# Hybrid decoder layer, fp32 on 8 cores: token-major input, all weight remainders on VectorE, a compact bias table, down products two groups behind

## The diff under test

The input comes token-major (`x2`: own and halo rows) and TensorE transposes it; the row norms are sums on VectorE. Keys, values and the halo's pool input are products of whole fp32 numbers from the raw pieces, and of the halo's tokens only the last 32 enter the pool input (four 32-row strips of TensorE, two channel tiles each). Scores and attended values are whole fp32 too. The bias comes as one table of distances (0.5 MB for 1 MB), and GpSimd masks it into its two halves; the gains come as single rows that GpSimd broadcasts. All remainders are on VectorE. The raw ring has 18 slots. The down products of a group follow two groups later, and the last group's are whole fp32, with no split. The FFN pieces are 0.5 MB, as before.

```diff
+PIECES = [("kv", i, 1, 512) for i in range(4)]
+PIECES += [("q", i, 1, 1024) for i in range(4)]
...
+PIECES += [("out", i, 1, 1024) for i in range(8)]
+LAG = 2
 for _g in range(GROUPS):
-    PIECES += [("gate_up", 4 * _g + i, COLS) for i in range(4)]
-    if _g:
-        PIECES += [("down", FF_TILES * (_g - 1) + c, COLS) for c in range(FF_TILES)]
-PIECES += [("down", FF_TILES * (GROUPS - 1) + c, COLS) for c in range(FF_TILES)]
...
+    PIECES += [("gate_up", 4 * _g + i, 1, 1024) for i in range(4)]
+    if _g >= LAG:
+        PIECES += [("down", 2 * (_g - LAG) + c, 1, 1024) for c in range(FF_TILES)]
+PIECES += [("down", 2 * (GROUPS - 2) + c, 1, 1024) for c in range(FF_TILES)]
+PIECES += [("last", h, 1, 1024) for h in range(2)]
...
+WHOLE = ("kv", "last")
+RAW, RING = 18, 8
...
-RAW, RING = 15, 8
-LO_BY_POOL = tuple(sorted(
-    [PIECE[("out", i)] for i in (0, 2, 4, 6)] + [FIRST_FFN + 1, FIRST_FFN + 4]
-    + list(range(FIRST_FFN + 8, len(PIECES) - 3, 6))))
...
             def load_piece(n):
-                if n >= RAW:
-                    await_lo(sp, n - RAW)
-                sp.dma_start(raw[:, n % RAW, 0:PIECES[n][2]], source(n)).then_inc(raw_in[n % RAW], 16)
...
-            for i in range(4):
-                sp.dma_start(x_raw[:, 2 * i:2 * i + 2, :].rearrange("p k t -> p (k t)"), xt[i]).then_inc(x_in[i], 16)
-                if i == 0:
-                    sp.dma_start(sm[:, :], small).then_inc(small_in, 16)
...
-            sp.dma_start(cst[:, :], consts).then_inc(const_in, 16)
+                for m in held_before(lambda m: True, RAW_AT, RAW, n):
+                    if m == PIECE[("kv", 3)]:
+                        sp.wait_ge(kv_full, 2)
+                    elif PIECES[m][0] == "kv":
+                        sp.wait_ge(kv_used, PIECES[m][1] + 1)
+                    else:
+                        sp.wait_ge(lo_done, SPLIT_RANK[m] + 1)
+                        if PIECES[m][0] == "u":
+                            sp.wait_ge(near_used, 1)
+                sp.dma_start(whole(n), source(n).rearrange("p (a b) -> p a b", a=PIECES[n][2])).then_inc(
+                    raw_in[raw_slot(n)], 16)
+            for h in range(2):
+                sp.dma_start(x_own[:, HALF * h:HALF * h + HALF], x2[OWN][:, HALF * h:HALF * h + HALF]).then_inc(x_in[h], 16)
+            load_piece(PIECE[("kv", 0)])
+            load_piece(PIECE[("kv", 1)])
+            sp.dma_start(x_halo[:, :], x2[HALO]).then_inc(halo_in, 16)
+            load_piece(PIECE[("kv", 2)])
+            load_piece(PIECE[("kv", 3)])
+            load_piece(PIECE[("q", 0)])
+            load_piece(PIECE[("q", 1)])
+            sp.dma_start(near_bias, bias_table).then_inc(bias_in, 16)
+            load_piece(PIECE[("q", 2)])
...
+            sp.dma_start(row_scale, rows[:, 0:POOL_WIDTH]).then_inc(scale_in, 16)
+            sp.dma_start(wp[:, :, :], w_pool).then_inc(wp_in, 16)
...
-            sp.wait_ge(sums_full, 1)
-            sp.dma_start(bias, bias_rows).then_inc(bias_in, 16)
...
         def _(pool):
-            def low(n):
-                low_piece(pool, nc.gpsimd.tensor_tensor, n, lo_by_pool)
-            nc.gpsimd.memset(vv[:, :, :, :].bitcast(F32), 0.0).then_inc(zeros_ready, 1)
+            nc.gpsimd.memset(mix_t[:, HI, 0:3, :].bitcast(F32), 0.0).then_inc(zeros_ready, 1)
+            pool.wait_ge(bias_in, 16)
+            pool.wait_ge(meant, 2)
+            nc.gpsimd.affine_select(bias[:, :, CUR, :], near_bias, [[0, HEADS], [-1, TOK]], ALU.is_ge, MASKED, base=0,
+                                    channel_multiplier=1)
+            nc.gpsimd.affine_select(bias[:, :, PREV, :], near_bias, [[0, HEADS], [1, TOK]], ALU.is_gt, MASKED, base=0,
+                                    channel_multiplier=-1).then_inc(table_ready, 1)
+            pool.wait_ge(first_in, 16)
+            pool.wait_ge(table_ready, 1)
+            nc.gpsimd.tensor_scalar(bias[:, :, PREV, :], bias[:, :, PREV, :], before, None, ALU.add).then_inc(bias_ready, 1)
+            pool.wait_ge(scale_in, 16)
+            nc.gpsimd.partition_broadcast(scale_b[:, :, :].rearrange("p g t -> p (g t)"), row_scale).then_inc(scale_ready, 1)
             pool.wait_ge(wp_in, 16)
-            pool.wait_ge(scale_in, 16)
-            nc.gpsimd.tensor_tensor(wp[:, :, :], wp[:, :, :], scale_b[:, :].rearrange("p (g d) -> p g d", g=POOL_GROUPS),
-                                    ALU.mult).then_inc(wp_scaled, 1)
-            for n in LO_BY_POOL:
-                low(n)
+            pool.wait_ge(scale_ready, 1)
+            nc.gpsimd.tensor_tensor(wp[:, :, :], wp[:, :, :], scale_b[:, :, :], ALU.mult).then_inc(wp_ready, 1)
+            pool.wait_ge(g_mix_in, 16)
+            nc.gpsimd.partition_broadcast(g_mix[:, :], row_mix).then_inc(g_mix_ready, 1)
+            pool.wait_ge(g_last_in, 16)
+            pool.wait_ge(logits_ready, HEADS)
+            nc.gpsimd.partition_broadcast(g_last, row_last).then_inc(g_last_ready, 1)
...
             def high(n):
-                act.wait_ge(raw_in[n % RAW], 16 * (n // RAW + 1))
-                if n >= RING:
-                    await_used(act, n - RING)
-                nc.scalar.copy(part(n, HI), raw[:, n % RAW, 0:PIECES[n][2]]).then_inc(hi_by_act, 1)
+                await_landed(act, n)
+                for m in held_before(lambda m: PIECES[m][0] not in WHOLE, SPLIT_AT, RING, n):
+                    await_used(act, m)
+                nc.scalar.copy(half(n, HI), whole(n)).then_inc(hi_done, 1)
...
+            def by_channels(b):
+                act.wait_ge(xt_full, 2 * b + 1)
+                for k in range(4):
+                    nc.scalar.activation(x_t[:, b, k, :], ps[:, (BANK_XT, BANK_XTH)[b][0], P * k:P * k + P], ACT.Copy,
+                                         scale=g_pre_mix[:, k:k + 1]).then_inc(xt_by_act, 1)
...
             def low(n):
-                if n not in LO_BY_POOL:
-                    low_piece(dve, nc.vector.tensor_tensor, n, lo_by_dve)
...
+            def mean_square(b, x):
+                nc.vector.tensor_tensor_reduce(out=scrap, in0=x, in1=x, scale=1.0 / D, scalar=eps_col, op0=ALU.mult,
+                                               op1=ALU.add, accum_out=x_mean[:, b:b + 1]).then_inc(meant, 1)
+            def by_channels(b):
+                dve.wait_ge(xt_full, 2 * b + 2)
+                nc.vector.tensor_tensor(x_t[:, b, 4:8, :],
+                                        ps[:, (BANK_XT, BANK_XTH)[b][1], :].rearrange("p (k t) -> p k t", k=4),
+                                        g_pre_mix[:, 4:8].unsqueeze(2).broadcast_to([P, 4, TOK]), ALU.mult).then_inc(xt_by_dve, 1)
...
+            for b in (OWN, HALO):
+                dve.wait_ge(kv_full, b + 1)
+                nc.vector.tensor_scalar(kv_tok[:, b, :], ps[:, BANK_KV[b], 0:4 * HEAD_DIM], rs_of[b], None,
+                                        ALU.mult).then_inc(kv_ready, 1)
...
+            def biased_logits(u):
+                for i in range(SLOTS_PER_UNIT):
+                    slot = SLOTS_PER_UNIT * u + i
+                    dve.wait_ge(scores_full, u + 1)
+                    nc.vector.tensor_tensor_reduce(
+                        out=logits[:, slot, :], in0=ps[:, BANK_SCORES[u][i % 2], 256 * (i // 2):256 * (i // 2) + 256],
+                        in1=bias[:, slot, :, :].rearrange("p b k -> p (b k)"), scale=-1.0, scalar=neg_sinks[:, slot:slot + 1],
+                        op0=ALU.add, op1=ALU.min, accum_out=stat[:, u, 0, i:i + 1]).then_inc(logits_ready, 1)
...
-            dve.wait_ge(bias_in, 16)
-            for slot in range(HEADS):
-                biased_logits(slot)
-                if slot >= 2 and slot % 2 == 0:
-                    negated_max(slot - 1)
+            dve.wait_ge(bias_ready, 1)
+            biased_logits(0)
+            sink_logits(0)
             low(PIECE[("u", 3)])
-            negated_max(HEADS - 1)
+            biased_logits(1)
+            sink_logits(1)
             normalise(0)
-            await_used(dve, PIECE[("u", 3)])
-            nc.vector.tensor_scalar(u_tok[:, HALO, :], ps[:, BANK_U[HALO], :], rs_of[HALO], None, ALU.mult).then_inc(u_halo_ready, 1)
+            dve.wait_ge(near_used, 1)
+            dve.wait_ge(near_ready, 1)
+            nc.vector.tensor_scalar(u_tok[:, HALO, :], ps[:, BANK_U[HALO], :], rs_near, None, ALU.mult).then_inc(u_near_ready, 1)
...
-            rest = list(range(FIRST_FFN + 8, len(PIECES)))
-            for g in range(GROUPS):
-                hidden(g)
-                for _ in range(2):
-                    if rest:
-                        low(rest.pop(0))
-                hidden_lo(g)
-                for _ in range(4):
-                    if rest:
-                        low(rest.pop(0))
...
+            for at, n in enumerate(FFN_PIECES):
+                what, i, _, _ = PIECES[n]
+                if what == "gate_up" and i % 4 == 3:
+                    hidden(i // 4)
+                if what == "gate_up" and i % 4 == 1 and i > 1:
+                    hidden_lo(i // 4 - 1)
```

(150 more changed lines are left out.)

733 lines of the change are left out of this document (325 added, 408 removed).

## The computation

```python
def reference(x, g_pre_mix, w_in, w_pool, pool_scale, rel_bias, sinks, w_out,
              g_post_mix, g_pre_ffn, w_gate, w_up, w_down, g_post_ffn):
    # x (1, 1024, 1024) float32; 8 query heads and 2 kv heads of 64; d_ff 2816
    h = rmsnorm(x, g_pre_mix)
    proj = h @ w_in                        # 1024 x 1280: u 512, q 512, k 128, v 128
    u, q, k, v = split(proj)
    # 4 channel groups, trailing means over 2/4/8/16 tokens minus the token, a 128x128 product each
    pool_out = multiscale_pool(u, w_pool, pool_scale)
    # window of 128 tokens: each block of 128 queries sees the previous and its own block of keys,
    # plus a bias by distance (32 buckets) and a learned sink in the denominator
    attn_out = sliding_window_attention(q, k, v, rel_bias, sinks)
    x = x + rmsnorm(concat(pool_out, attn_out) @ w_out, g_post_mix)
    h = rmsnorm(x, g_pre_ffn)
    f = (silu(h @ w_gate) * (h @ w_up)) @ w_down
    return x + rmsnorm(f, g_post_ffn)
```

## Baseline

| | |
|---|---|
| time, median of 3 runs | 181.92 us (180.98 to 183.11) |
| span of the profiled execution (slowest core) | 180.6 us (cores: 177.1 to 180.6) |
| PE (TensorE matmul) busy | 159.3 us, 88% |
| DVE (VectorE) busy | 142.5 us, 79% |
| ACT (ScalarE) busy | 119.6 us, 66% |
| POOL (GpSimd) busy | 47.0 us, 26% |
| moved by DMA | 49.34 MB, 273 GB/s in the mean |
| remainders on DVE (L215) | x70, 106.6 us, mean 1561 ns |
| remainders on POOL (L215) | x16, 43.9 us, mean 2746 ns |
| high parts on ACT (L284) | x86, 84.0 us, mean 1028 ns |

### One profiled run, no edit

The page is one execution under the profiler, slowest core; times in us unless marked ns, Lnnn a source line. Parts: engine busy times, 40 slices in busy tenths (PEclk is TensorE's granted clock), DMA queues, the critical chain, the costliest instruction groups (busy, mean ns, idle before and its releaser), DMA issues.

```text
span 180.6 us, 2193 instructions; the slowest of 8 cores (177.1 to 180.6 us)
## 1 busy us (share of the span) xinstructions
PE 159.3 (88%) x762; PEld 131.4 (73%) x762; DVE 142.5 (79%) x177; ACT 119.6 (66%) x184; POOL 47.0 (26%) x22
## 2 busy tenths in 40 slices
PE   6678793979779999599999969999999999999970
PEld 6676791668559988568878858888888888888750
DVE  0476007274999899998899999999999999997724
ACT  3478045325767996499698929595967769596560
POOL 2000000040050699024505230514234150505000
PEclk9999755799999999969999999999999999999996
DMA  6899939999999999984998999999999999993003
GB/s 118 192 309 302 334 124 290 254 290 285 373 336 318 339 388 284 259 306 131 311 288 260 365 280 337 350 329 338 338 329 325 302 322 329 314 344 123 0 0 116
DMA packets 14411, 49.34 MB, mean 273 GB/s; under 512 B 1728, under 2 KB 1728, under 8 KB 14272
## 3 DMA queue, kind: packets, MB, share of 16 engines
q1 hardware_dynamic: 14400, 49.20, 86.0%
HBM read 48.67 MB, written 0.52 MB: 272 GB/s over the span
## 4 chain that ended last, share of the span: by engine, by line
PE 41%; DVE 24%; DMA 17%; ACT 8%; issue 5%; SPq 3%; DVEq 0%; ACTq 0%
DVE split L215 16%; PE ps L638 11%; PE ps L639 10%; PE ps L640 10%; DMA raw<-w_down 10%; DMA cst<-consts 6%; ACT split L284 6%; PE ps L682 3%; SPq L229 2%; DVE x_raw L490 2%; DVE stat L500 1%; PE ps L740 1%; PE ps L816 1%; SPq L232 1%; PE ps L795 1%
## 5 line engine op out<-in xcount | busy, mean ns | idle before, releaser
L215 DVE TENSOR_TENSOR split<-raw,split 128x1024 fp32r<-128x1024 f32 (+1 forms) x70 | 106.6, 1561 | 9.0 <-ACT split L284 7.5
L284 ACT CAST split<-raw 128x1024 fp32r<-128x1024 f32 (+1 forms) x86 | 84.0, 1028 | 3.3 <-DMA raw<-w_kv 2.1
L215 POOL TENSOR_TENSOR split<-raw,split 128x1024 fp32r<-128x1024 f32 x16 | 43.9, 2746 | 84.3 <-ACT split L284 84.3
L638 PE MATMUL ps<-split,attn 128*128 128x512 f32 x88 | 36.1, 410 | 0.0
L639 PE MATMUL ps<-split,attn 128*128 128x512 f32 x88 | 35.0, 397 | 0.0
L640 PE MATMUL ps<-split,attn 128*128 128x512 f32 x88 | 34.9, 397 | 0.0
L638 PE MATMUL ps<-split,xg 128*128 128x512 f32 (+1 forms) x40 | 15.9, 398 | 8.8 <-DVE split L215 8.8
L640 PEld LDWEIGHTS ps<-split,attn 128*128 128x128 f32 x88 | 16.9, 193 | 3.8
L638 PEld LDWEIGHTS ps<-split,attn 128*128 128x128 f32 x88 | 16.9, 192 | 3.5 <-issue 0.2
L639 PEld LDWEIGHTS ps<-split,attn 128*128 128x128 f32 x88 | 17.0, 193 | 3.3
L415 ACT CAST q_parts<-ps 128x256 fp32r<-128x256 f32 x11 | 4.1, 373 | 20.8 <-PE ps L816 20.8
(11 more groups left out here) (102 smaller groups left out, 185.5 us busy)
## 6 DMA issues: line engine op xcount, KB each, us to landing
raw<-w_gate_up SPq DMA_DIRECT2D x44, 512.0 KB, 11.6
raw<-w_down SPq DMA_DIRECT2D x22, 512.0 KB, 11.1
raw<-w_out SPq DMA_DIRECT2D x8, 512.0 KB, 14.3
raw<-w_q SPq DMA_DIRECT2D x4, 512.0 KB, 10.0
raw<-w_u SPq DMA_DIRECT2D x4, 512.0 KB, 14.6
x_raw<-xt SPq DMA_DIRECT2D x4, 256.0 KB, 6.3
raw<-w_kv SPq DMA_DIRECT2D x4, 256.0 KB, 6.8
squares<-bias_rows SPq DMA_DIRECT2D x1, 1024.0 KB, 6.5
```

Of the source, the lines that this page charges most:

```text
L215: subtract(part(n, LO), raw[:, n % RAW, 0:PIECES[n][2]], part(n, HI).bitcast(F32), ALU.subtract).then_inc(done, 1)
L284: nc.scalar.copy(part(n, HI), raw[:, n % RAW, 0:PIECES[n][2]]).then_inc(hi_by_act, 1)
L638: nc.tensor.matmul(to, x[HI], w[HI], start=start, stop=False)
```

## A guess before measuring

It took a chain of latencies to bound the kernel ahead of the FFN, then TensorE with DMA busy too. 182 - 12 (front) - 2 (stalls) + 1 (last products) + 1 (loads) is 170; 2 for the clock: 168 us, range 161 to 177.

## Timing with the edit

The edit cost 5.2% of the run time.

| | before | after |
|---|---|---|
| time, median | 182.51 us (180.98 to 184.6) | 191.57 us (190.03 to 192.43) |
| ratio | | 1.052, 95% interval 1.043 to 1.061: slower |
| span of the profiled execution | 180.6 us | 190.6 us (cores: 187.1 to 190.6) |
| PE / DVE / ACT / POOL busy, us | 159.3 / 142.5 / 119.6 / 47.0 | 155.4 / 129.6 / 115.0 / 10.3 |
| moved by DMA | 49.34 MB | 46.92 MB |

Some executions had cores at a granted clock near 0.8, where the others have 0.90 to 0.97, and took 10 to 20 us longer; the ratios leave them out, and where a kernel had no other executions, its cores at the usual clock are compared.

A forecast was written before the change was run, and what follows sets the result against it.

The forecast's parts named there:

- the front: Ahead of the FFN: scores at about 32 us instead of 43.9, FFN opening near 64 us, minus 12 us.
- a chain on GpSimd: Ahead of the scores: masks, bias and broadcasts on GpSimd, on which the scores wait; no time of its own given.
- the 2 us that it gave for the clock: At the start: fewer half-clock stretches could give 2 us more, taking 170 to 168 us.
- The strongest way to the other side: Slow GpSimd chain contending with VectorE, scores at 45 us, VectorE behind in the FFN: 186 us; slower by over 1%: 0.09.
- Mean squares: In the front: mean squares no longer wait for a table or TensorE.
- the span from scores to residual: Between scores and residual: 32 us that change little, minus contended subtractions, plus dearer fp32 products.
- All remainders on VectorE: In the FFN: VectorE takes 8.1 us a group, just below TensorE's 8.7; 2 us of stalls saved.
- The FFN: From residual to tail: TensorE's 100 us kept, less 2 us of stalls, plus 1 us for the last whole products.
- the last products: At the end of the FFN: the last whole products add 1 us.
- the lead of the loads: In the FFN: DMA needs 360 GB/s, more than it moves; the ring of 18 carries most, some 1 us lost.

## Afterwards

### Why the prediction was wrong

**The main cause.** The prediction was 168 us, faster; the kernel took 191.6 us, 1.052 (1.043 to 1.061) times the kernel before. The step that failed is the front: the prediction put the scores at 32 us and the residual that opens the FFN at 64 us, and they came at 47.5 and 80.6 us. It named a chain on GpSimd on which the scores wait, and gave it no term of its own. That chain cost the front. A select, or a broadcast behind an add or a product, or a product behind a broadcast, started 6.1 to 11.0 us after all that it waited for was ready, with nothing in the profile but idle time. With the select and the broadcasts taken out of the changed kernel, their results brought ready by DMA (1.8 MB more) and the waits for them gone, the scores ran at 33.0 us, the residual came at 66.4 us, and the kernel took 177.4 and 178.3 us: 13.8 us less than the changed kernel, and below the kernel before. With the queries and the loads freed of their waits but the instructions kept, nothing was gained (185.9 to 191.3 us from core to core, for 185.4 to 190.6), so it is the instructions that cost, whichever of their results is waited for. Of the 23.6 us by which the forecast was missed, 16.6 lie before the residual and 5.5 in the FFN; the rest is about the 2 us that it gave for the clock.

The Trainium skill's "GPSIMD Engine Reference", section "2.1 Instruction dispatch", says that the first call to a freshly loaded kernel on this engine pays about 6 us (5.95) for loading code, "with no visible profile instruction". The gaps of 6.1 to 7.0 us met while DMA was idle or draining agree with it in size and in being invisible; that code is loaded in them no row here shows, and with weights streaming they were longer, up to 13.5 us.

**Why no single wait was the culprit.** The start costs reached the critical path in three ways: the queries' tile held the row to be broadcast, the loads waited for a broadcast from 18 to 56 us, and the pooled branch needed the pooling weights, scaled by GpSimd. With the queries freed alone the scores came 14.6 us earlier, the residual 4.6 us, and the time, 190.8 us, stayed within the noise: the pooled branch waited 4.8 us for the pooling weights, the loads began again at 57.6 us, and the FFN, now short of weights, took 113.4 us for 110.0. With the loads freed alone the kernel took 197.9 us, 6.3 more: the gaps grew from 6.9, 7.0 and 6.1 to 10.7, 8.7 and 8.1 us. With both freed the gaps were 13.3 and 11.0 us, the pooling weights were done at 61.6 us and the residual came at 82.5. So the stop in the loads, which looked like a loss, had bought shorter gaps; early loads and an early GpSimd came together only with the instructions taken out.

**That the gap is a start cost** and no wait for data was shown by one spare select of 8 columns put first: it began at 14.6 us, 13.5 us after the memset, and the real selects then began at 17.5 us for 27.75. The time fell only by 2.6 us, to 189.0, since the next change of kind, met while DMA moved 265 GB/s, took 13.1 us for 6.9.

**The strongest way to the other side**, as the prediction put it, was a slow GpSimd chain that contends with VectorE, with scores at 45 us, and a VectorE that falls behind TensorE by half a microsecond a group in the FFN: 186 us in all, at a chance of 0.09. The late scores are what happened, though not by slow work (0.8 to 2.9 us an instruction) or by contention (the remainders' median was 1224 ns). That VectorE falls behind did not happen: from 110 to 170 us it was busy 9.3 to 9.5 us in 10, and TensorE 10.00 in 10.

**Mean squares, the clock, the span from scores to residual.** The mean squares no longer waited for a table, as predicted, and 46.9 MB moved for 49.3. The 2 us for fewer stretches at the lower clock did not come: the slowest core's mean granted clock was 0.913 for 0.944. From scores to residual it took 33.2 us (33.4 without GpSimd's select and broadcasts) for 32.2 before; "little change" was right.

**All remainders on VectorE.** The prediction had this as a gain of 2 us by fewer stalls, and by itself the step held. In the kernel before, this part alone gave 179.2 us, 0.982 (0.974 to 0.990), and from the residual to the end 102.0 us for 104.5: VectorE's longest remainder beside GpSimd had been 3434 ns, and without it none was over 1227 ns. The Trainium skill's "GPSIMD Engine Reference", section "1. Specifications", states that the two engines share their interfaces to SBUF, with contention for VectorE's instructions with two SBUF inputs, which a remainder is. The trace agrees: 3434 ns beside GpSimd for 1220 alone.

**The FFN.** The prediction read from two windows, 120 to 140 us, that TensorE was busy 10.00 us in 10 from the residual to the tail; from 100 to 110 us the kernel before had 8.59. It kept the 104.5 us from the residual to the end, with 2 us fewer of stalls and 1 us more each for the last products and for the lead of the loads. It took 110.0 us, and 109.2 us without GpSimd's select and broadcasts, so this is another part of the change; and not the remainders on VectorE, by which the FFN got shorter in the kernel before.

The two traces give the terms: from the residual to the first product 3.8 us for 2.2; a wait of 4.4 us for 1.4 for a group's hidden product, which stood behind three more remainders; eleven products at 0.43 us behind that wait for six at the FFN's opening (0.2 us lost on each, 1.0 us); and 3.45 us for the last whole products, where twelve split ones at 0.23 take 2.8. That is some 6.3 us by this count, for 5.4 measured. The loads cost nothing: no landing of weights is in the changed kernel's chain behind the residual. Moving the first group's hidden product ahead did not give it back (192.0 us): the wait was gone, but the products ran at the lower of the two clocks (1.2 GHz; 0.43 us each) at the opening, and again after a wait of 1.9 us at the next group. Which of interleaved residuals, earlier transposes and fewer idle products at the opening (14 for 20) costs these 5 us stays open, and so does the part of the down products two groups behind, which no run isolates.

**What is left of the change.** With the select and the broadcasts out, all of the change gave 177.4 and 178.3 us; its remainders on VectorE alone gave 179.2. The other parts brought the residual 8.3 us forward, from 74.7 to 66.4, and lost 7.2 us of it in the FFN, 109.2 for 102.0.

### What to carry to other kernels

Before giving GpSimd a select, a broadcast or another unusual instruction, look in a trace for idle time in front of it, count 6 to 8 us for each such change of kind with idle DMA and 8 to 13 us while weights stream, and look who needs its result: here it saved 1.8 MB of loads and cost 13.8 us. When a trace shows "issue" in front of a GpSimd instruction, take the instruction out rather than the waits for it: freeing one wait, or two, brought nothing or made the kernel slower. And a second engine that takes every fifth of the subtractions can cost the first one more than it takes off it: VectorE alone was 1.8% faster.

### What the runs showed of the hardware that was not expected

- GpSimd's idle time in front of a changed kind of instruction goes with the DMA load: 5.8 to 7.7 us with DMA idle or running out, 10.7 to 13.5 us at 257 to 330 GB/s. With DMA busy for a part of the time it was between: 6.2 us at 134 GB/s in the mean, 8.1 at 92, 8.7 at 116, 11.0 at 184. The other engines are not what lengthens it: it was 10.7 us with all of them idle and DMA at 330 GB/s, and 5.8 us with TensorE and VectorE busy and DMA at 11.
- It was paid again when the kind changed back (broadcast, product, broadcast), not only at the first use. Not every change costs: from select to add there was none, and none from the memset to the two-input product in the kernel without select and broadcasts, where the product followed the landing of its tile.
- The first select of the program, put right behind the memset, started 13.5 us after it, though its inputs were there.
- The idle time before the first real select did not help it: GpSimd had stood idle for 15 us before the bias table landed at 16.5 us, and the select still began 11.0 us after that.
